# Who makes the rests of the weight blocks in the band feed-forward

### What does this kernel compute?

```python
def swiglu(x, w_gu, w_down):
    g, u = jnp.split(x @ w_gu, 2, axis=-1)
    return (jax.nn.silu(g) * u) @ w_down

# S = 512, D_MODEL = 1024, D_FF = 2816, DEPTH = 2
for layer in range(DEPTH):
    h = h + 0.5 * swiglu(rmsnorm(h, ffn_norm[layer, 0]), ffn_w_gu[layer, 0], ffn_w_down[layer, 0])
    hn = rmsnorm(h, mix_norm[layer])
    if layer < N_A_LAYERS:       # layer 0: RG-LRU mixer
        h = h + rg_lru_block(hn, ...)
    else:                        # layer 1: sliding-window attention
        h = h + swa_sink_attention(hn, k_band, v_band, valid, ...)
    h = h + 0.5 * swiglu(rmsnorm(h, ffn_norm[layer, 1]), ffn_w_gu[layer, 1], ffn_w_down[layer, 1])
    if layer == N_A_LAYERS - 1:
        k_band, v_band, valid = shared_kv(h, kv_norm, w_kv, pos)
return rmsnorm(h, final_norm)
```

### What does the change do?

`rest_on_pool(b)` says whether GpSimd makes the rest of block b. For the 66 blocks of the band feed-forward it was true for 17 (places 3, 5, 9, 13 and so on to 65, counted from 1), and is now always false; VectorE, which made 49, makes all 66, in the order of the stream. The blocks before it, of the mixer and its output projection among them, keep their engine.

```diff
-def place_in_stage(b):
-
-    return b - max(start for start in (OUT, *FFN, Q, O) if start <= b)
-
-
 def rest_on_pool(b):
 
 
     if b < FFN[0]:
         return b >= RING and b not in (OUT + 5, OUT + 7)
-    n = place_in_stage(b) + 1
-    return n in (3, 5) or n > 5 and n % 4 == 1
+    return False
```

### What does the profiler show before the change?

The page is one execution under the profiler, slowest core; times in us unless marked ns, Lnnn a source line. Parts: engine busy times, 40 slices in busy tenths (PEclk is TensorE's granted clock), DMA queues, the critical chain, the costliest instruction groups (busy, mean ns, idle before and its releaser), DMA issues.

```text
span 836.6 us, 8422 instructions; the slowest of 8 cores (829.8 to 836.6 us)
## 1 busy us (share of the span) xinstructions
PE 748.7 (89%) x3294; PEld 528.6 (63%) x3294; DVE 405.7 (48%) x452; ACT 294.8 (35%) x385; POOL 279.5 (33%) x123
## 2 busy tenths in 40 slices
PE   4999999999999999997988577899999978997775
PEld 2778788888888888885876465688763412631211
DVE  3763213333212444579678998899962112221001
ACT  4642223333212333334274565678720001310001
POOL 0164454444444764446611543444420000000000
PEclk9999999999999999998999887999999999999998
DMA  8823332323331242322921457989999999999994
GB/s 244 301 87 114 121 122 87 99 101 101 101 97 54 85 143 101 101 100 74 311 93 51 151 178 250 303 249 333 341 318 343 313 341 315 343 311 342 325 335 149
DMA packets 47606, 165.77 MB, mean 198 GB/s; under 512 B 6224, under 2 KB 6352, under 8 KB 47568
## 3 DMA queue, kind: packets, MB, share of 16 engines
q1 hardware_dynamic: 46320, 163.99, 59.9%
q10 hardware_dynamic: 1248, 1.25, 0.6%
HBM read 164.96 MB, written 0.26 MB: 197 GB/s over the span
## 4 chain that ended last, share of the span: by engine, by line
PE 59%; DVE 17%; DMA 15%; issue 3%; ACT 3%; SPq 1%; POOL 0%; DVEq 0%; ACTq 0%
PE bank L1410 14%; PE bank L1412 14%; PE bank L1411 14%; PE bank L1500 6%; DMA raw_early<-weights_dram 6%; DVE w_lo L479 5%; DMA raw_ring<-weights_dram 5%; DMA raw_late<-weights_dram 2%; DVE lru_x L1052 2%; DMA raw_products_lo<-weights_dram 2%; PE bank L1512 2%; DVE w_extra L479 2%; PE bank L1484 1%; PE bank L1485 1%; PE bank L1486 1%
## 5 line engine op out<-in xcount | busy, mean ns | idle before, releaser
L479 POOL TENSOR_TENSOR w_lo<-raw_early,w_hi 128x1024 fp32r<-128x1024 f32 (+1 forms) x83 | 207.5, 2508 | 234.0 <-ACT w_hi L598 233.9
L1410 PE MATMUL bank<-hg_hi,w_hi 128*128 128x512 f32 x384 | 152.3, 397 | 17.6 <-DVE w_lo L479 12.8
L598 ACT ACTIVATE w_hi<-raw_early 128x1024 fp32r<-128x1024 f32 (+1 forms) x102 | 105.3, 1039 | 163.4 <-PE bank L1412 144.2
L1412 PE MATMUL bank<-hg_hi,w_lo 128*128 128x512 f32 x384 | 151.1, 393 | 0.0
L1411 PE MATMUL bank<-hg_lo,w_hi 128*128 128x512 f32 x384 | 150.9, 393 | 0.0
L1410 PEld LDWEIGHTS bank<-hg_hi,w_hi 128*128 128x128 f32 x384 | 73.1, 190 | 34.7 <-issue 14.1
L942 DVE TENSOR_TENSOR tmp<-bank,rstd 128x512 f32<-128x512 f32 x44 | 30.1, 691 | 114.8 <-PE bank L1412 114.8
L1411 PEld LDWEIGHTS bank<-hg_lo,w_hi 128*128 128x128 f32 x384 | 73.2, 191 | 15.5 <-issue 0.2
L1412 PEld LDWEIGHTS bank<-hg_hi,w_lo 128*128 128x128 f32 x384 | 72.9, 190 | 15.4
L1410 PE MATMUL bank<-act_hi,w_hi 128*128 128x512 f32 x176 | 68.6, 390 | 0.5 <-DVE act_lo L1002 0.5
L1411 PE MATMUL bank<-act_lo,w_hi 128*128 128x512 f32 x176 | 68.5, 389 | 0.0
(11 more groups left out here) (295 smaller groups left out, 1209.4 us busy)
## 6 DMA issues: line engine op xcount, KB each, us to landing
raw_early<-weights_dram SPq DMA_DIRECT2D x136, 512.0 KB, 7.5
raw_late<-weights_dram SPq DMA_DIRECT2D x42, 512.0 KB, 15.7
h<-weights_dram SPq DMA_DIRECT2D x28, 512.0 KB, 9.7
raw_ring<-weights_dram SPq DMA_DIRECT2D x24, 512.0 KB, 19.2
raw_scaled<-weights_dram SPq DMA_DIRECT2D x12, 512.0 KB, 13.9
raw_stream_hi<-weights_dram SPq DMA_DIRECT2D x10, 512.0 KB, 18.2
raw_stream_lo<-weights_dram SPq DMA_DIRECT2D x10, 512.0 KB, 18.9
raw_products_lo<-weights_dram SPq DMA_DIRECT2D x9, 512.0 KB, 19.1
```

The source lines that it names most:

```text
L479: unit.tensor_tensor(lo[:, cols], raw(b)[:, cols], hi[:, cols].bitcast(F32), ALU.subtract).then_inc(done, 1)
L598: nc.scalar.activation(weight_slot(n)[0][:, cols], raw(n)[:, cols], ACT.Copy).then_inc(w_rounded, 1)
L1410: nc.tensor.matmul(dst, hi, x_hi[:, k, :], start=(k == 0), stop=False)
L1412: mm = nc.tensor.matmul(dst, lo, x_hi[:, k, :], start=False, stop=(k == k_tiles - 1))
```

### What were the times without the change?

| | |
|---|---|
| time before, median of 3 runs | 836.42 us (834.89 to 837.19) |
| the profiled execution's own time | 838.82 us |
| its span (core 5, the slowest) | 836.6 us |
| busy: TensorE / VectorE / ScalarE / GpSimd | 748.7 / 405.7 / 294.8 / 279.5 us |
| rests on GpSimd (line 479) in the whole kernel | 83, mean 2508 ns |
| chain that ended last | TensorE 59%, VectorE 17%, DMA 15% |
| loads over the span | 165.77 MB, mean 198 GB/s |

### Did it help?

New time over old: 0.9955, so close to no change.

The changed kernel took 832.1 us, the median of 4 runs (831.47 to 832.48), against 835.79 us for the kernel before in 4 runs on the same chip: ratio 0.9955, 95% interval 0.9943 to 0.9968. So in the medians the change makes the kernel faster by 0.3 to 0.45%, or 2.7 to 3.7 us. All medians and ratios here leave out the runs in which the cores of one die ran at a lower clock than those of the other and took over 1% longer.

What follows compares the result with a forecast made beforehand. The prediction took TensorE to limit the stage and full DMA queues the end from 620 us; of 3.6 us idle load time at 550 to 560 us it took 3.2 us off, giving 833.2 us, range 829.0 to 837.0.

Steps and rivals of the forecast that it cites:

- VectorE is full, but partly with waiting: Band feed-forward, 518 to 618 us: VectorE busy 10.00 of 10.00 us, of which 17 x 1.6 = 27 us or more is waiting.
- VectorE gains about 8 us in the stage: Band feed-forward: 27 us of VectorE waiting removed, 17 x 1.14 = 19 us of work added, about 8 us gained.
- The stage ends 4 to 5 us earlier: Band feed-forward: TensorE, busy 9.8 of 10 us, can't follow all the way, so the stage ends 4 to 5 us earlier.
- The end gets only what lay idle in the loads: From 620 us DMA queues are full, so the kernel's end moves only by DMA time idle before; 3.2 us taken off.
- that is less than the stage: Kernel end: it gains less than the stage, 3.2 us against 4 to 5 us.
- The hole is worth 3.6 us, of which 3.2 come back: Loads at 550 to 560 us, DMA share 0.63 and 210 GB/s: filling to 330 GB/s gives 3.6 us, 3.2 taken.
- The way to the slower side: VectorE's queue, 19 us more work: blocks reach TensorE later, hole widens about 3 us, kernel takes 840 us; chance slower 0.10.

### Why was the prediction right?

It gave 833.2 us, within 829.0 to 837.0, and the kernel took 832.1 us, 0.45% less than the 835.79 us of before beside it.

The main cause of the measured gain: VectorE and GpSimd both read SBUF for a rest (the part of a weight block that rounding leaves over), and VectorE had stood still meanwhile. With all 66 rests of the band feed-forward (the stage) its busy time there fell from 97.0 to 89.0 us, the stage from 103.6 to 98.9 us, and the loads, which had waited for places that the rests free, brought 1.54 MB more by 640 us, worth 4.6 us of the time behind. With 17 subtracts on GpSimd added to the changed kernel, which nobody uses or waits for, VectorE's 64 rests in the stage went from 75.4 to 99.4 us, the stage from 98.9 to 117.1 us and the kernel to 844.1 us (ratio 1.0074 to before). With memsets in their place, which only write, the rests stayed at 75.4 us and the stage at 98.9 us.

Step by step:

- VectorE is full, but partly with waiting. Right. Two rests had taken 3.92 us beside one of GpSimd; now three take 3.48 us. The prediction put the waiting at 17 x 1.6 = 27 us; the sums give 26.3 us in the rests and 28.0 us with VectorE's other instructions (8.0 us less busy with 17 x 1.18 = 20.0 us more work). With idle subtracts on GpSimd VectorE ended the rest beside each 1.08 us behind GpSimd's end, so that rest waited for the end of the subtract. The prediction's reason, that the two hold each other up when both work on SBUF, was too wide: beside GpSimd's memsets, which also work on SBUF, the rests kept their 1.16 us. The Trainium skill says this in "SBUF — State Buffer", section "Who interferes with whom": a VectorE instruction with two SBUF inputs contends with a GpSimd instruction that reads SBUF, not with one that only writes it. The trace agrees on both: 2.91 us for a rest that met a subtract, 1.16 us beside memsets.
- VectorE gains about 8 us in the stage. Right in sum: its busy time in the stage fell by 8.0 us. The rests alone gave 6.3 us of it (81.75 to 75.44 us), as each one more cost 1.18 us and not 1.14; the other 1.7 us came from instructions that the prediction had not counted, such as one of 128x512 that took 2.13 us and now takes 0.69.
- The stage ends 4 to 5 us earlier, because TensorE can't follow all the way. Right: 98.9 us against 103.6, with TensorE busy 97.3 of 103.6 us before and 95.4 of 98.9 after. With most of the 17 rests left out altogether, 16.8 us less work for VectorE shortened the stage by only 3.4 us more, and TensorE was then busy 94.7 of 95.6 us. Its ends are modelled, so this is not a measure of its peak.
- The end gets only what lay idle in the loads. Right. With the first 7 of the 17 rests given back to GpSimd the stage was still 2.2 us shorter than before, but the kernel took as long (ratio 1.0001, 0.999 to 1.0012), as the hole in the loads at 550 to 560 us was there again (261 GB/s on the mean of the cores, against 247 before and 303 with the change). Over all the kernels run the end moved with the megabytes loaded up to 640 us, to within 0.8 us.
- And that is less than the stage. For the change itself this missed: the mean span of the profiled executions fell by 5.1 us, and on a second chip that of all cores near full clock (mean granted clock 0.96 or more) fell by 4.3 us, about as much as the stage's 4.7 us. Only the time of the slowest core, 3.7 us and 2.7 us less, fell by less.
- The hole is worth 3.6 us, of which 3.2 come back. Mis-sized in two ways that nearly cancel, so the close number is partly luck. The hole was read off one core, with 210 GB/s; the mean of the eight was 247 GB/s, and it rose to 303, (303 - 247) x 10 / 332 = 1.7 us. The stretches around it, which the prediction put at nothing, gave more: 0.49 MB at 520 to 550 us and 0.36 MB at 560 to 570 us, or 1.5 and 1.1 us. In all it was 1.54 MB, worth 4.6 us. The 3.2 us lie between the 3.7 and 2.7 us of the medians.
- The way to the slower side, in which one queue on VectorE has no slack around the drains and the kernel takes 840 us, did not come. VectorE is busy 8.0 us less in a stage 4.7 us shorter, so it has 3.3 us more slack, not less.

Of the full rate of the loads the Trainium skill says in "HBM Reference", section "Specifications (TRN2)", that a core effectively gets about 358 GB/s. The trace's mean stays below that, with 332 GB/s from 660 to 800 us at a DMA share of 1.00; single stretches of 10 us reach 358.

What stays open is whether the 10 late rests cost anything at the end. With them on GpSimd the ratio was 0.998 (0.9965 to 0.9996), which meets the interval of the change; on the cores near full clock the kernel was 4.0 us shorter than before, against 4.3 us with the change on another chip.

### What carries over to other kernels?

Before a subtract or another operation with two SBUF inputs is given to GpSimd to relieve VectorE, look at VectorE's own instructions beside it: if the same shape takes 1.2 us alone and 2.5 to 3.5 us next to GpSimd, the helper may cost more than it takes over (here 28.0 us of waiting for 17 rests, 1.6 us each, against 1.2 us of work). VectorE counts as busy while it is held up, so its busy share doesn't tell; the spread of the durations of one shape does. And where a stretch behind is bound by loads, value a speedup ahead of it by the load time that lies idle there and that it fills, over all its stretches and on all cores, and not by the time that the stage loses: the two were alike for this change (4.6 and 4.7 us), but 2.2 us off the stage gave nothing with the early rests on GpSimd.

### What was not expected of the hardware?

- Memsets on GpSimd, 2.99 us for three of 128x1024 float32, left VectorE's rests beside them at 1.16 us each, while a subtract of the same shape of 1.98 us made one take 2.91 us. The memset only writes, so it is the reading that counts.
- The stage's length was the same on all eight cores to within 0.2 us (103.55 to 103.69 us before, 98.9 to 99.0 us after), while their spans differed by 7 us. What differs lies around the stage: in the changed kernel it began at 510.6 to 515.9 us, and from its end to the end of the span were 213.9 to 216.1 us. Why is not shown.
